# An expert's down weights in one transfer of four adjacent rows per partition

## What was changed

w_down is loaded with one transfer per expert instead of two. Partition p now gets the four consecutive rows 4p to 4p+3 (16 KB in a row in HBM) instead of rows p, 128+p, 256+p and 384+p (4 KB each). Chunk c of the contraction is then made of rows c, c+4, c+8, ..., so the transposes of `hid` take every fourth column. TensorE waits once for the whole transfer ahead of the down product instead of once for each half.

```diff
+        hid_rows = hid.rearrange("r (p c) -> r c p", c=NF)
...
-        dn_in = [sem(f"dn_in{k}") for k in range(4)]
+        dn_in = [sem(f"dn_in{s}") for s in range(2)]
...
             def load_down(e, s):
-                for half in range(2):
-                    src = (w_down[bass.ds(e, 1)].rearrange("o (c p) d -> (o p) c d", p=P)
-                           if not isinstance(e, int) else w_down[e].rearrange("(c p) d -> p c d", p=P))
-                    cs = slice(half * NF // 2, (half + 1) * NF // 2)
-                    sp.dma_start(dn_raw[:, s, :].rearrange("p (c d) -> p c d", c=NF)[:, cs, :], src[:, cs, :]
-                                 ).then_inc(dn_in[2 * s + half], 16)
+                sp.dma_start(dn_raw[:, s, :], w_down[bass.ds(e, 1)].rearrange("o (p c) d -> (o p) (c d)", c=NF)
+                             if not isinstance(e, int) else w_down[e].rearrange("(p c) d -> p (c d)", c=NF)
+                             ).then_inc(dn_in[s], 16)
...
                 for c in range(NF):
-                    last = pe.transpose(bank[7][:, c * CAP:(c + 1) * CAP], hid[:, c * P:(c + 1) * P],
-                                        ident[0:CAP, 0:CAP])
+                    last = pe.transpose(bank[7][:, c * CAP:(c + 1) * CAP], hid_rows[:, c, :], ident[0:CAP, 0:CAP])
                 last.then_inc(hidT_ps, 1)
...
             def down(n, i, s):
                 pe.wait_ge(hidT_ready, n + 2)
                 for h in range(2):
                     pe.wait_ge(ye_ready[h], n + 1)
+                pe.wait_ge(dn_in[s], 16 * i + 16)
                 for c in range(NF):
-                    if c % (NF // 2) == 0:
-                        pe.wait_ge(dn_in[2 * s + c // (NF // 2)], 16 * i + 16)
                     for h in range(2):
```

## The computation

```python
def expert_block(args):                     # 128 rows of one of 64 experts
    xe, e = args
    hid = jax.nn.silu(xe @ w_gate[e]) * (xe @ w_up[e])     # [rows, 512]
    return hid @ w_down[e]                                 # [rows, 1024]
...
h = _rmsnorm(x, g_mix[l]); proj = h @ w_in[l]              # 512 x 1024 @ 1024 x 7168
x = x + merged @ w_out[l]                                  # gated mixers
h2 = _rmsnorm(x, g_ffn[l]).reshape(-1, D_MODEL)
y_moe = _hier_moe(h2, ...)                                 # top group of 8, then top 2 of its 8 experts
x = x + y_moe.reshape(x.shape)
return _rmsnorm(x, g_final)
```

## The kernel as it stood

| what | before |
|---|---|
| measured, median of 3 | 1459.25 us |
| profiled execution, span | 1456.4 us |
| TensorE matmuls busy | 1385.2 us (95%) |
| VectorE, ScalarE busy | 1048.0 us, 842.8 us |
| TensorE's share of the chain that ended last | 92% |
| DMA packets, bytes over the span | 73809, 459.82 MB, mean 316 GB/s |
| w_down transfers | 128 of 1024 KB, 15.1 us to landing |
| w_gate, w_up transfers | 64 of 2048 KB each, 20.5 and 20.1 us to landing |

### One profiled run, no edit

How to read it: one execution, slowest core, us unless ns; L and a number is a source line. 1 busy time by engine, 2 the same in 40 slices (tenths; PEclk the granted TensorE clock), 3 DMA queues, 4 the chain that set the end, 5 groups by cost and what they waited for, 6 DMA issues and landing times.

```text
span 1456.4 us, 19191 instructions
## 1 busy us (share of the span) xinstructions
PE 1385.2 (95%) x5606; PEld 881.2 (61%) x5606; DVE 1048.0 (72%) x1369; ACT 842.8 (58%) x1073; POOL 285.2 (20%) x290
## 2 busy tenths in 40 slices
PE   7999999999759999999999999999999999999990
PEld 5888888888645555555555555555555555555540
DVE  5755555554668788788788788788788787787854
ACT  5433322332266676676676676676677677676741
POOL 0000000000032232232232232222221121133211
PEclk9999999999879999999999999999999999999995
DMA  8532323333369999999999999999999999999944
GB/s 284 217 100 87 100 87 99 88 110 122 145 250 365 409 414 412 409 410 406 407 411 415 414 407 414 412 409 412 405 406 410 407 410 404 415 413 417 399 157 174
DMA packets 73809, 459.82 MB, mean 316 GB/s; under 512 B 11200, under 2 KB 11200, under 8 KB 57280
## 3 DMA queue, kind: packets, MB, share of 16 engines
q1 hardware_dynamic: 68512, 451.23, 78.6%
q0 software_dynamic: 5280, 8.40, 1.7%
HBM read 453.63 MB, written 10.81 MB: 319 GB/s over the span
## 4 chain that ended last, share of the span: by engine, by line
PE 92%; DVE 2%; issue 1%; ACT 1%; DMA 1%; POOL 1%; POOLq 0%; DVEq 0%; SPq 0%; ACTq 0%
PE bank L662 33%; PE y_ps L686 31%; PE bank L513 14%; PE y_ps L513 6%; PE bank L585 3%; PE bank L651 3%; PE bank L674 1%; PE bank L530 0%; PE bank L607 0%; DMA gu_raw<-in_xT 0%; DVE resid L1205 0%; DMA gu_raw<-y_rows 0%; POOL rst L497 0%; PE y_ps L596 0%; ACT w_hi L826 0%
## 5 line engine op out<-in xcount | busy, mean ns | idle before, releaser
L1128 DVE TENSOR_TENSOR w_lo_r<-gu_raw,w_hi 128x1024 fp32r<-128x1024 f32 x512 | 594.4, 1218 | 125.5 <-ACT w_hi L826 125.2
L826 ACT ACTIVATE w_hi<-gu_raw 128x1024 fp32r<-128x1024 f32 x512 | 505.6, 1047 | 134.5 <-PE bank L662 87.2
L686 PE MATMUL y_ps<-dn_raw,b_sp 128*64 128x512 f32 x1024 | 453.1, 595 | 0.7 <-ACT b_sp L837 0.7
L662 PE MATMUL bank<-w_hi,xs 128*128 128x512 f32 x1024 | 415.6, 406 | 3.5 <-DVE w_lo_r L1128 1.8
L662 PE MATMUL bank<-w_lo_r,xs 128*128 128x512 f32 x1024 | 401.7, 392 | 0.0
L686 PEld LDWEIGHTS y_ps<-dn_raw,b_sp 128*64 128x64 f32 x1024 | 135.0, 137 | 284.8 <-issue 284.0
L662 PEld LDWEIGHTS bank<-w_hi,xs 128*128 128x128 f32 x1024 | 192.6, 188 | 98.3 <-issue 52.6
L662 PEld LDWEIGHTS bank<-w_lo_r,xs 128*128 128x128 f32 x1024 | 193.1, 189 | 37.3
L436 POOL DMA_INDIRECT y_rows<-arena,sca_idx x64 | 74.0, 1156 | 567.5 <-issue 506.8
L843 ACT ACTIVATE arena<-y_ps 64x512 f32<-64x512 f32 x64 | 37.8, 590 | 164.8 <-PE y_ps L686 164.5
L513 PE MATMUL bank<-dn_raw_r,arena_r 128*128 128x512 f32 x320 | 125.5, 392 | 0.0
(11 more groups left out here) (174 smaller groups left out, 1355.7 us busy)
## 6 DMA issues: line engine op xcount, KB each, us to landing
gu_raw<-in_w_gate SPq DMA_DIRECT2D x64, 2048.0 KB, 20.5
gu_raw<-in_w_up SPq DMA_DIRECT2D x64, 2048.0 KB, 20.1
dn_raw<-in_w_down SPq DMA_DIRECT2D x128, 1024.0 KB, 15.1
arena<-in_w_in SPq DMA_DIRECT2D x56, 512.0 KB, 3.6
gu_raw<-y_rows SPq DMA_DIRECT2D x4, 1024.0 KB, 7.9
arena<-in_w_out SPq DMA_DIRECT2D x7, 512.0 KB, 3.3
gu_raw<-in_xT SPq DMA_DIRECT2D x4, 512.0 KB, 7.3
resid<-in_x SPq DMA_DIRECT2D x1, 2048.0 KB, 8.0
```

The lines of the kernel that those rows point to most:

```text
L662: last = pe.matmul(bank[b], xs[:, s, u * UC + c, :], part[:, k % RING, c * FE:(c + 1) * FE], start=(u == 0 and c == 0 and part is w_hi), s ...
L686: last = pe.matmul(bank[4 + h][0:CAP, :], hidT[:, c, :], dn_raw[:, s, c * D + h * HALF:c * D + (h + 1) * HALF], start=(c == 0), stop=(c == ...
L826: act.activation(w_hi[:, k % RING, :], gu_raw[:, 2 * s + half, u * UC * FE:(u + 1) * UC * FE], ACT.Copy).then_inc(hi_done, 1)
L1128: dve.tensor_tensor(w_lo[:, k % RING, :], gu_raw[:, 2 * s + half, u * UC * FE:(u + 1) * UC * FE], w_hi[:, k % RING, :].bitcast(F32), ALU.s ...
```

## A guess before measuring

The prediction took TensorE to bound the expert loop, with the DMA engines also full but the transfer off the path. Its sum was 1459.25 - 0 (load) + 0 (strided read), that is 1459 us, range 1455 to 1474.

## On the chip

New time over old: 1.0087, so slower.

The kernel after takes 1470.85 us (median of 4 runs, 1470.42 to 1472.71); the kernel before took 1458.87 us (median of 4) beside it. The ratio is 1.0087, 95% interval 1.0073 to 1.0102: slower by 12.0 us. The profiled execution spans 1469.2 us, 12.8 us over the 1456.4 us of before.

The account below looks back on a forecast made before the run.

Parts of the forecast that it names:

- forecast of no change: Whole kernel: 1459 us, range 1455 to 1474; within 0.2% given 0.52, faster 0.13, slower 0.35.
- What bounds the kernel: Expert loop: TensorE sets the pace, busy 200 us of 200, though the DMA engines show a share of 1.01.
- The new load is off the path: w_down transfer and its waits: saving 0 in the loop, at most 1 or 2 us where it fills and drains.
- Two readings on the way: w_down: issued at 912.4 us, just after down products began at 905.3; single transfer lands about when the second half did.
- I expect the read to keep its rate: Four strided weight loads per expert in the activations' transposes: on the path, 0.33 us now, added cost 0.
- The slower side: Same transposes: VectorE's strided-write factor 1.6 adds 0.2 us per expert, 13 us, giving 1472 us; slower by over 0.2% 0.35.

## Looking back

### Why the forecast of no change was wrong

**The main cause.** The loss is the strided read of TensorE's weight loads in the transposes of `hid`. With the stride alone put into the kernel before, the kernel took 1472.67 us against 1458.32 us beside it (ratio 1.0095, interval 1.0078 to 1.0112); with the whole change but adjacent columns in the transposes it took 1458.57 us (ratio 1.0002, interval 0.9992 to 1.0011). Each of these two kernels does as much work as the whole change, but multiplies columns of `hid` with rows of w_down that do not belong together. One such weight load went from 139 to 213 ns. Four of them, one after the other, took 0.33 us before and 0.56 us after, and the expert period went from 15.62 to 15.84 us. Over 64 experts 0.22 us makes 14 us. The stretch from the first to the last transpose of `hid` grew by 13.3 us (980.6 to 993.9 us), and the kernel after entered it 0.7 us sooner; the whole kernel lost 12.0 us by its medians, 12.8 us between the two profiled executions.

**What bounds the kernel: right.** The forecast had TensorE set the pace, with the DMA engines nearly full beside it. In 200 us of the loop TensorE was busy 200 us before and after, at a granted clock of 1.00 each time, and 0.23 us more of transposes showed as 0.22 us more of period. A DMA share of 1.00 in a window says that transfers were always under way, not that TensorE waited for them. The DMA engines were closer behind than the forecast saw: in the kernel before, ScalarE, which splits the gate weights, waited 47.2 us for w_gate in 23 waits. With the new load alone these waits were gone and w_down landed 3.6 us sooner (11.5 against 15.1 us in the median), for no gain in time, so TensorE had lost nothing by them.

**The new load is off the path: right.** The forecast gave it 0 in the loop and at most 1 to 2 us at its ends. Alone it moved the time by 0.25 us, within the interval. Two readings on the way were off without harm: w_down is asked for as the down products end, at 912.4 us (they start at 905.3 and take 7.08 us), and not just after they begin; and the single transfer, forecast to land about when the second half did, landed sooner (after 11.5 us, against a median of 15.1 us over the halves). Longer packets (25600 fewer over the kernel) and one wait instead of two saved nothing that can be measured, because TensorE waited for neither form of the transfer: in the whole run it stood idle before the down products for 0.7 us, and that for ScalarE's copy of the transposed `hid`.

**"I expect the read to keep its rate": wrong, the step that failed.** The forecast saw that the transposes' weight loads are on the path, but set their added cost at 0 without a row of a strided TensorE read to say so. The term was 0.22 us per expert, 12.0 us in the kernel's time. The four loads are back to back on the engine that sets the pace, and the whole of the slower read showed in the period.

**The slower side was sized about right.** It borrowed the factor 1.6 of a VectorE operation (2070 against 1284 ns for 1024 floats with a strided and an adjacent write), added 0.2 us per expert, 13 us in all, and came to 1472 us. The factor measured on TensorE is 0.56/0.33 = 1.7, and the measured time 1470.85 us. That a factor of VectorE's write fitted TensorE's read was luck: no row linked the two. What the profile did offer was the exposure, 21 us of loads in a row on the limiting engine, against a gain of 0 to 2 us. With no possible gain on the path and one unpriced cost on it, the odds lay on the slower side, and the forecast gave that side only 0.35.

**What it isn't.** The price does not wait for a stride of 16 bytes. With every second float read in place of every fourth, the kernel took 1472.61 us and a load 212 ns. The Trainium skill, page Advanced Engine Details and Errata, section Memory Cachelines, says that SBUF has 16-byte lines, that at least two hits on a line are needed to absorb the latency, and that a different line per access is penalised. The load at a stride of four floats, one hit per 16 bytes, agrees (213 ns against 139). Read as a rule, it would let a stride of two floats, with two hits per 16 bytes, run at full rate, and it did not: for TensorE's weight loads of floats the measurement decides. Why the load slows down in hardware stays open.

### What to carry to other kernels

When a layout change buys a longer DMA run by making an on-chip read strided, ask which engine pays and whether it is the one that sets the pace: here TensorE paid 0.22 us per expert for a transfer that nobody waited for. If the reordering is wanted, give it to an engine with slack: with the product on VectorE writing the chunks apart and the transposes reading adjacent columns, the kernel with the new load took 1458.57 us, level with the kernel before (1458.32 us). To see whether such a load is exposed, compare the period between two fixed points of the loop rather than TensorE's busy share, which was 100% from 840 to 1040 us in all of these runs.

### What the runs showed of the hardware

- A TensorE weight load of 64 partitions x 128 floats took 139 ns with adjacent floats, 212 ns with every second and 213 ns with every fourth (medians, at a granted clock of 1.00 through nearly all of the loop). The cost has one step within these strides; strides above four floats weren't tried.
- Four such loads in a row took 0.33 us adjacent and 0.56 us strided, so from one start to the next 0.064 and 0.116 us ((0.33 - 0.139)/3 and (0.56 - 0.213)/3).
- A VectorE product of 64x512 floats took 683 ns with adjacent writes and 1048 ns with each group of four floats written 128 floats apart.
- The time to landing depended on how far the transfers had fallen behind. These are medians for w_down in us, by the stretch of the expert loop in which the transfer was issued, from one profiled execution each:

| kernel | period | 440 to 640 | 640 to 840 | 840 to 1040 | 1040 to 1240 | 1240 to 1420 |
|---|---|---|---|---|---|---|
| before | 15.62 | 9.7 | 14.4 | 15.5 | 16.8 | 18.2 |
| stride alone, old load | 15.83 | 7.6 | 9.2 | 10.9 | 10.5 | 10.8 |
| new load alone | 15.62 | 9.7 | 12.1 | 12.9 | 11.1 | 12.5 |
| after | 15.84 | 8.9 | 10.8 | 10.9 | 9.7 | 9.1 |

In the kernel before, the same form of transfer took twice as long to land at the end of the loop as at its start, as if the DMA engines were slightly slower than TensorE and a backlog grew. A period longer by 0.2 us, or the new form of the load at the old period, kept the time from growing like that. None of it reached the kernel's time within 64 experts; whether a longer loop would in the end have held up TensorE wasn't tried, and why the new form lands sooner at the same period isn't shown.
